# Summing the sample's six expert rows on TensorE from one transfer, and scaling the last rows on VectorE

### What is the reference?

```python
comb = jnp.sum((eidx[..., None] == jnp.arange(N_EXPERTS)) * wts[..., None], axis=-2)
...
a = jax.nn.silu(g) * u * comb[..., None].astype(h.dtype)
routed = jnp.einsum('tef,efd->td', a, p['w_down'])
shared = (jax.nn.silu(h @ p['w_sg']) * (h @ p['w_su'])) @ p['w_sd']
return routed + shared
...
x = x + g2[:, None] * lax.map(lambda hs: moe_ffn(hs, p), h2)
...
y_prompt = rms(xp) * g_final
y_sample = rms(xs) * g_final
```

### What does the change do?

The sample's rows are no longer loaded rank by rank. Its places in `y_rows` are renumbered to 0, 1, 2 and 4, 5, 6, and one transfer brings them in on 128 partitions, two to a token with three rows each. Before the first expert ScalarE lays out the matching weights, TensorE transposes them and ScalarE copies them back (`WTQ`); in the tail TensorE sums all six rows of the sample with three stationary matrices. For prompt tiles 0 and 1 TensorE takes rank 2 as a fourth one, and ScalarE scales rank 1. Tile 3 now has three ranks on TensorE, and GpSimd's addition for that tile is gone. All five last scalings are one vector instruction each. The diff, cut to its core:

```diff
-ON_PE = [(5, 4, 3), (5, 4, 3), (5, 4, 3), (5, 4), (5, 4, 3)]
+ON_PE = [(5, 4, 3, 2), (5, 4, 3, 2), (5, 4, 3), (5, 4, 3)]
...
+            place = lambda k: k + (k >= 3)
             for k in (5, 4, 3, 2, 1):
...
-                    sp.dma_start(YW[k], y_ranks[0:TP, k, :].rearrange("(t p) d -> p t d", p=P)).then_inc(rank_ld[k], 16)
-                    sp.dma_start(YS[k], y_ranks[TP:T, k, :]).then_inc(rank_ld[k], 16)
+                    sp.dma_start(YW[k], y_ranks[0:TP, place(k), :].rearrange("(t p) d -> p t d", p=P)).then_inc(rank_ld[k], 16)
...
+                if t < 4:
+                    sp.dma_start(y_row(t, 0), y_ranks[t * P:t * P + P, 0, :]).then_inc(yb_ld[t], 16)
                 else:
+                    sp.dma_start(YQ, y_rows[TP * YK:T * YK, :].rearrange("(q f) d -> q f d", f=4)[:, 0:3, :]).then_inc(yb_ld[t], 16)
...
-            pool.tensor_tensor(y_row(3, 2), y_row(3, 2), y_row(3, 3), ALU.add).then_inc(third_added, 1)
...
-                if t < 3:
-                    pool.wait_ge(x_scaled, LAM_BASE + t + 1)
-                    pool.wait_ge(gf_ld, 16)
-                    pool.tensor_tensor(X[:, t, :], X[:, t, :], GF, ALU.mult).then_inc(y_ready, 1)
...
             pe.wait_ge(sg_silu, 2)
+            pe.wait_ge(wts_ready, LAM_BASE + 1)
+            for x in range(3):
+                last = pe.transpose(bank[3][:, x * TS:x * TS + TS], WTS[:, x, :], IDENT[0:TS, 0:TS])
+            last.then_inc(wtq_done, 1)
             pe.wait_ge(hg_staged, 1)
             turn_in()
+            pe.wait_ge(wtq_ready, LAM_BASE + 1)
...
+            pe.wait_ge(acc_ready, 1)
+            shared_out(4)
+            pe.wait_ge(yb_ld[4], 16)
+            for x in range(3):
+                for n in range(2):
+                    last = pe.matmul(sd_out(4, n), WTQ[:, x, :], YQ[:, x, 512 * n:512 * n + 512], start=False, stop=(x == 2))
+            last.then_inc(sd_done, 1)
...
             diagonals(0)
+            for x in range(3):
+                for g in range(2):
+                    k = x + 3 * g
+                    ins = act.activation(WTS[:, x, :].rearrange("p (q g) -> p g q", g=2)[:, g, :], IDENT[0:TS, 0:TS], ACT.Copy, scale=W6[0:TS, 4, k:k + 1])
+            ins.then_inc(wts_ready, 1)
+            act.wait_ge(wtq_done, LAM_BASE + 1)
+            act.copy(WTQ.rearrange("p x s -> p (x s)"), bank[3][:, 0:3 * TS]).then_inc(wtq_ready, 1)
...
-            act.wait_ge(rank_ld[3], RANK_IN[3])
-            act.activation(y_row(3, 3), y_row(3, 3), ACT.Copy, scale=W6[:, 3, 3:4]).then_inc(third_scaled, 1)
+            gate_rows(1)
             act.wait_ge(rank_ld[2], RANK_IN[2])
-            first_term(3)
-            first_term(0)
-            gate_rows(1)
-            first_term(1)
-            first_term(2)
+            first_term(2, 2)
+            first_term(3, 2)
             diagonals(2)
+            act.wait_ge(rank_ld[1], RANK_IN[1])
+            first_term(0, 1)
+            first_term(1, 1)
+            act.wait_ge(sd_done, 1)
             diagonals(3)
-            first_term(4)
-            act.wait_ge(sd_done, 1)
-            diagonals(4)
             for t in range(NT):
                 act.wait_ge(fin_x, t + 1)
-                squares(t, y_row(t, 0), sq_done, 2 * NT + t)
-                if t < 3:
-                    act.wait_ge(rs_ready, 2 + NT + t)
-                    act.activation(X[:, t, :], X[:, t, :], ACT.Copy, scale=RS[:, t:t + 1]).then_inc(x_scaled, 1)
+                squares(t, y_row(t, 0) if t < 4 else US, sq_done, 2 * NT + t)
...
+            def routed_sample():
+
+                dve.wait_ge(sd_done, NT)
+                for n in range(2):
+                    s = slice(512 * n, 512 * n + 512)
+                    ins = dve.tensor_tensor(US[:, s], sd_out(4, n), G2[1][0:TS, s], ALU.mult)
+                chain(ins)
+                dve.tensor_tensor(X[0:TS, 4, :], X[0:TS, 4, :], US, ALU.add).then_inc(fin_x, 1)
...
-            for t in range(4):
-                if t < 3:
-                    dve.wait_ge(yb_first, t + 2)
-                else:
-                    dve.wait_ge(third_added, LAM_BASE + 1)
+            for t in (2, 3):
+                dve.wait_ge(yb_first, t - 1)
                 add_rank(t, 1)
-            for t in range(NT):
+            routed(0)
+            dve.wait_ge(gf_ld, 16)
+            for t in range(1, 4):
                 routed(t)
-            dve.wait_ge(gf_ld, 16)
+                finish(t - 1)
+            routed_sample()
             finish(3)
             finish(4)
```

More of the change, by code:

```diff
@@ L228, in build @@
         EJ = at(a_tmp + 4736, TOPK, NE)
-        DIAG = [at(o, n, P) for o, n in ((a_tmp + 4608, 3), (a_tmp + 2048, 3), (a_tmp + 2432, 3), (a_tmp + 2816, 2), (a_tmp + 4608, 3))]
+        DIAG = [at(o, n, P) for o, n in ((a_tmp + 4608, 4), (a_tmp + 2048, 4), (a_tmp + 2560, 3), (a_tmp + 4608, 3))]
+        WTS = at(a_tmp + 3200, 3, P)[0:TS]
+        WTQ = at(a_keep + 1152, 3, TS)
+        YQ = at(a_att + 4096, 3, 2 * D)[:, :, 0:D]
+        US = at(a_tmp, D)[0:TS]
         FREED = {5: 4, 4: 0, 3: 1, 2: 2}
@@ L233, in build @@
         YW[0] = at(gu_base[3], 4, D)
-        YS = {k: DN[j][0:TS, 0, :] for k, j in FREED.items()}
-        YS[1] = DN[3][0:TS, 0, :]
-        YS[0] = at(a_tmp, D)[0:TS]
         def y_row(t, k):
-            if t == 4:
-                return YS[k]
             return DN[(0, 1, 2, 4)[t]][:, 1, :] if k == 1 else YW[k][:, t, :]
@@ L288, in build @@
         rank_ld[1] = in0_ld[1]
-        RANK_IN = {5: 48, 4: 48, 3: 48, 2: 48, 1: 80}
-        third_scaled, third_added, x_scaled, y_late = lam_sum, lam_exp, lam_neg, lam_bc
+        RANK_IN = {5: 32, 4: 32, 3: 32, 2: 32, 1: 80}
+        wts_ready, wtq_done, wtq_ready = lam_sum, lam_exp, lam_neg
         LAM_BASE = 1
@@ L463, in _ @@
                     sp.dma_start(GF, g_final.rearrange("(a n) -> a n", a=1).to_broadcast([P, D])).then_inc(gf_ld, 16)
-                for k in (1, 0) if t == 4 else (0,):
-                    sp.dma_start(y_row(t, k), y_ranks[t * P:t * P + ROWS[t], k, :]).then_inc(yb_ld[t], 16)
+                if t < 4:
+                    sp.dma_start(y_row(t, 0), y_ranks[t * P:t * P + P, 0, :]).then_inc(yb_ld[t], 16)
+                else:
+                    sp.dma_start(YQ, y_rows[TP * YK:T * YK, :].rearrange("(q f) d -> q f d", f=4)[:, 0:3, :]).then_inc(yb_ld[t], 16)
             for t in range(NT):
-                if t < 3:
-                    sp.wait_ge(y_ready, t + 1)
-                else:
-                    sp.wait_ge(y_late, LAM_BASE + t - 2)
+                sp.wait_ge(y_ready, t + 1)
                 r = ROWS[t]
@@ L576, in _ @@
             pool.wait_ge(logit_done, 1)
-            pool.iota(RECI, pattern=[[2 * P * YK, NT], [2, 8]], base=-NONE, channel_multiplier=2 * YK)
+            for g in range(2):
+                pool.iota(RECI[:, :, 3 * g:3 * g + 3], pattern=[[2 * P * YK, NT], [2, 3]], base=8 * g - NONE, channel_multiplier=2 * YK)
             pool.iota(ITEMS, pattern=[[1, IC]], base=0, channel_multiplier=0, allow_small_or_imprecise_dtypes=True)
             chain(pool.iota(PLACES, pattern=[[1, SLOT]], base=0, channel_multiplier=0, allow_small_or_imprecise_dtypes=True))
-            pool.tensor_copy(RECF, RECI).then_inc(rec_ready, 1)
+            pool.tensor_copy(RECF[:, :, 0:6], RECI[:, :, 0:6]).then_inc(rec_ready, 1)
             pool.wait_ge(sidx_ready, 1)
@@ L634, in _ @@
             pool.wait_ge(gathered[1], (pairs + 1) * 16)
-            pool.wait_ge(third_scaled, LAM_BASE + 1)
-            pool.wait_ge(yb_first, 1)
-            pool.tensor_tensor(y_row(3, 2), y_row(3, 2), y_row(3, 3), ALU.add).then_inc(third_added, 1)
+            pool.sem_inc(pool_mark)
             for t in range(NT):
@@ L1215, in routed_out @@
                 last.then_inc(sd_done, 1)
-            for t in range(NT):
+            for t in range(4):
                 if t in (2, 3):
@@ L1220, in _ @@
                     shared_out(t)
-                if t == 4:
-                    pe.wait_ge(acc_ready, 1)
-                    shared_out(4)
                 routed_out(t)
+            pe.wait_ge(acc_ready, 1)
[5 more added lines that the diff above has]
+            last.then_inc(sd_done, 1)
         @block.scalar
@@ L1483, in _, with first_term @@
             act.wait_ge(gu_done, pairs * 2)
-            def first_term(t):
-                acc = y_row(t, 2)
-                act.activation(acc, acc, ACT.Copy, scale=W6[0:ROWS[t], t, 2:3]).then_inc(yb_first, 1)
+            def first_term(t, k):
+                act.activation(y_row(t, k), y_row(t, k), ACT.Copy, scale=W6[:, t, k:k + 1]).then_inc(yb_first, 1)
             def gate_rows(s):
@@ L1987, in finish @@
                 dve.wait_ge(rs_ready, 2 + NT + t)
-                dve.scalar_tensor_tensor(out=X[0:r, t, :], in0=X[0:r, t, :], scalar=RS[0:r, t:t + 1], in1=GF[0:r, :], op0=ALU.mult, op1=ALU.mult).then_inc(y_late, 1)
```

(31 more changed lines are left out.)

### Where does the old version spend its time?

How to read it: one execution, slowest core, us unless ns; L and a number is a source line. 1 busy time by engine, 2 the same in 40 slices (tenths; PEclk the granted TensorE clock), 3 DMA queues, 4 the chain that set the end, 5 groups by cost and what they waited for, 6 DMA issues and landing times.

```text
span 1122.6 us, 19305 instructions
## 1 busy us (share of the span) xinstructions
PE 1049.0 (93%) x6464; PEld 651.3 (58%) x6465; DVE 403.6 (36%) x951; ACT 279.3 (25%) x733; POOL 305.1 (27%) x503
## 2 busy tenths in 40 slices
PE   4999999999998999999999999999999999999890
PEld 1677755556765447765656555656565666666430
DVE  3633301655754227722222212222222222222167
ACT  3200004666654005011111112111111111111242
POOL 1000002003521000523334333333434343434223
PEclk9999999999999999999999999999999999999995
DMA  8722245007840008489989999999999999999941
GB/s 332 288 75 75 76 169 183 1 1 263 289 166 1 1 0 332 176 325 414 350 329 416 414 416 414 415 414 409 391 371 355 411 412 416 411 397 382 315 174 65
DMA packets 80516, 304.31 MB, mean 271 GB/s; under 512 B 13478, under 2 KB 15592, under 8 KB 63064
## 3 DMA queue, kind: packets, MB, share of 16 engines
q1 hardware_dynamic: 63560, 268.26, 61.5%
q0 software_dynamic: 16256, 33.08, 7.8%
q10 hardware_dynamic: 656, 2.36, 0.5%
HBM read 290.26 MB, written 33.82 MB: 289 GB/s over the span
## 4 chain that ended last, share of the span: by engine, by line
PE 57%; DMA 4%; DVE 3%; issue 2%; POOL 1%; ACT 1%; SPq 0%; ACTq 0%; POOLq 0%
PE bank L1133 27%; PE bank L1140 15%; PE bank L1055 5%; PE bank L1126 3%; DMA arena<-in_w_down 2%; PE bank L1145 2%; DMA arena<-y_rows 1%; DVE arena L1993 1%; PE bank L741 1%; PE bank L742 1%; POOL arena L586 1%; PE bank L1184 1%; PE bank L1061 1%; DMA y_rows<-arena 1%; DVE arena L2011 1%
## 5 line engine op out<-in xcount | busy, mean ns | idle before, releaser
L1133 PE MATMUL bank<-arena 128*64 128x256 f32 x2880 | 329.0, 379 | 10.4 <-issue 8.7
L1133 PEld LDWEIGHTS bank<-arena 128*64 128x64 f32 x2880 | 246.2, 137 | 115.9 <-issue 59.9
L1977 DVE COPY arena<-bank 128x512 f32<-128x512 f32 x90 | 62.3, 692 | 326.2 <-PE bank L1126 326.2
L1140 PE MATMUL bank<-arena 128*64 128x512 f32 x728 | 176.3, 601 | 2.4 <-ACT arena L1479 1.5
L1472 ACT COPY arena<-bank 128x128 f32<-128x128 f32 x90 | 23.9, 266 | 405.2 <-PE bank L1145 405.2
L601 POOL DMA_INDIRECT arena<-h_rows,arena x93 | 98.2, 1056 | 82.8 <-POOL arena L598 78.2
L609 POOL DMA_INDIRECT y_rows<-arena x91 | 93.2, 1024 | 85.7 <-POOL arena L606 80.2
L790 PE MATMUL bank<-arena 128*128 128x288 f32 x448 | 108.9, 406 | 0.3 <-DVE arena L1624 0.3
L1971 DVE COPY arena<-bank 128x512 f32<-128x512 f32 x91 | 63.0, 692 | 103.0 <-PE bank L1140 99.8
L790 PEld LDWEIGHTS bank<-arena 128*128 128x128 f32 x448 | 85.0, 190 | 24.5 <-issue 1.1
L1140 PEld LDWEIGHTS bank<-arena 128*64 128x64 f32 x728 | 52.0, 136 | 68.1 <-issue 66.4
(11 more groups left out here) (293 smaller groups left out, 1106.6 us busy)
## 6 DMA issues: line engine op xcount, KB each, us to landing
arena<-in_w_gate SPq DMA_DIRECT2D x64, 1024.0 KB, 13.8
arena<-in_w_up SPq DMA_DIRECT2D x64, 1024.0 KB, 16.9
arena<-in_w_down SPq DMA_DIRECT2D x64, 1024.0 KB, 14.3
arena<-in_w_ada SPq DMA_DIRECT2D x8, 2048.0 KB, 11.2
arena<-in_w_in SPq DMA_DIRECT2D x5, 2048.0 KB, 8.0
arena<-in_w_ada SPq DMA_DIRECT2D x8, 1024.0 KB, 17.9
arena<-y_rows SPq DMA_DIRECT2D x4, 2048.0 KB, 11.0
arena<-in_w_out SPq DMA_DIRECT2D x2, 2048.0 KB, 9.8
```

The costliest lines, as they stand in the source:

```text
L1133: last = pe.matmul(bank[0][n * SLOT:n * SLOT + SLOT, 0:2 * P].rearrange("p (g f) -> p g f", f=P), HGT[:, k % 4, k // 4, :], w[:, :, n * P: ...
L1140: last = pe.matmul(bank[3][n * SLOT:n * SLOT + SLOT, :], AE[:, f, :], DN[j][:, f, 512 * n:512 * n + 512], start=(f == 0), stop=(f == 1))
L1977: dve.tensor_copy(hgt, bank[1][:, :]).then_inc(hgt_ready, 1)
```

### How fast was the old version?

| | us |
|---|---|
| median of 3 runs | 1121.87 (1121.69 to 1123.21) |
| the profiled execution's own time | 1124.38 |
| its span in the profile | 1122.6 |
| busy: TensorE matmul / VectorE / ScalarE / GpSimd | 1049.0 / 403.6 / 279.3 / 305.1 |

### What happened to the run time?

Faster: a run takes 1.0% less time than it did.

| | before | after |
|---|---|---|
| median, us | 1121.78 (4 runs, 1120.82 to 1123.21) | 1109.83 (4 runs, 1108.97 to 1112.23) |
| ratio to before, 95% interval | | 0.9896 [0.9876, 0.9916] |
| the profiled execution's own time / its span | 1124.38 / 1122.6 | 1108.97 / 1107.2 |

What follows compares the result with a forecast made beforehand. The prediction took the vector engine to set the end in the tail: 6.1 and 6.3 us saved, 3.8 us added, net 8.6 us, with rank 1 about 1 us earlier a 9.5 us saving. Forecast 1112.7 us, 8 in 10 between 1110.4 and 1115.4.

Steps and rivals of the forecast that it cites:

- The vector stretch: Tail, from rank 1's landing to the end: 41.5 us of almost only vector work, to lose 8.6 us net.
- additions slowed by GpSimd's multiplication: Tail, vector additions into X: 3.27 us beside GpSimd against 1.22 alone, giving back 2.05 us three times, 6.1 us.
- instructions that leave: Tail, vector engine: rank 1 of tiles 0 and 1, the sample's rank additions and multiplication go, saving 6.3 us.
- that come in: Tail, vector engine: three final scalings at 1.28 us are added, costing 3.8 us.
- The landing of rank 1: Ahead of the tail: four early sample loads go, 1 MB less queued, so rank 1 lands about 1 us earlier.
- The start of the experts: New weight turning falls where ScalarE idles 4.94 us; three small transposes cost TensorE about 0.4 us.
- TensorE in the tail: Three more prompt-tile rank products, 1.7 us each; tile 3 done near 1096 us, just when the vector engine wants it.
- the way to the other side: Tail: waiting for rank 2 lowers TensorE's clock, the vector engine waits 13.6 us, 1126 us; slower given 0.03.

### Why the prediction fell short

The kernel got faster by two mechanisms of like size, and the forecast had sized one of them.

**The vector stretch: right.** The forecast said that the stretch from rank 1's landing to the last scaling would lose 8.6 us: 6.1 us of additions slowed by GpSimd's multiplication, 6.3 us of instructions that leave, 3.8 us that come in. The trace gives 9.03 us, 41.43 to 32.40. By group, the four additions into X went from 11.0 to 4.9 us (-6.1), rank additions from ten to six (-5.2), the sample's multiplication left (-1.2), and final scalings went from two to five (+3.8). That GpSimd's multiplication is what slowed the additions is shown: put back into the changed kernel, with ScalarE's scaling that feeds it and ends before it begins, it brought the additions back to 11.0 us and made the stretch 2.8 us longer. The Trainium skill ("SBUF — State Buffer", section "SBUF: two separate sides") says that VectorE with two SBUF inputs and GpSimd share a port pair that one of them holds for its whole instruction; the trace agrees, an addition that started 0.42 us into a multiplication of 2.60 us took 3.27 us and ended 1.09 us after it, where one alone takes 1.23 us.

**The landing of rank 1: the right direction, the wrong size.** This is the step that failed. The forecast took the four early loads of the sample's rows for 1 MB less in the queue and gave them "about 1 us"; at the 414 GB/s that the engines reach here, even the bytes alone come to 2.5 us. The load's wait ahead of the vector engine, from rank 1's first issue, fell from 15.27 to 9.54 us, 5.7 us; the last expert's scatter fell from 6.91 to 5.79 us as well. Taking the four loads out of the way alone, in the kernel before, cut that wait to 7.36 us. Bytes are not the cause: 1 MB more in two loads onto 128 partitions left the time at 1110.76 us (ratio 0.9889, against 0.9896 for the change itself). The form is: four loads of 256 KB onto 64 partitions ("narrow") took the changed kernel to 1118.62 us (0.9961), and the same count and bytes onto 128 partitions to 1111.76 us (0.9901). While narrow loads were in flight the DMA engines were at a full busy share and moved 209 GB/s in 4 us before the change, where after it they moved 359. The trace before has the sign: the page's slice near the end with the DMA engines in the 9s is at 315 GB/s, where earlier slices in the 9s reach 416, and the four loads of 256 KB landed 19.0 us after their issue in the median, the loads of 2 MB issued just ahead of them after 11.0. Pricing a load by bytes over the best rate assumed that the load itself reaches that rate.

The Trainium skill ("SBUF — State Buffer", section "Door 1: The DMA port swizzle") says that partitions 0 to 63 reach only eight of the sixteen SBUF ports, at half the rate, about 218 GB/s for a long transfer. The 209 GB/s of that stretch fits. With the narrow loads moved to the end, where they run by themselves, the rate was 209 GB/s again, and every packet of that stretch took over 200 ns, 328 in the mean, where packets at 414 GB/s took 161. No run here looks at a single port or loads several rows to each of 64 partitions, so the ports as the reason are argued, not shown. At half rate 1 MB would cost 2.5 us more than at 414 GB/s, whereas the pair of four narrow and four wide loads differs by 5.2 us in the wait for rank 1 (13.86 against 8.62). Narrow loads slow others beside themselves: with the four narrow ones 679 packets of 4 KB took over 200 ns (36%), with the wide ones 110 (6%), and the narrow loads have only 256 packets.

**The start of the experts: the wrong size the other way.** The forecast gave the new transposes 0.4 us. From the end of the shared expert's products to the first gate product it was 1.22 us before (481.57 to 482.79) and 3.06 us after (480.85 to 483.91), 1.8 us more. The transposes are 0.33 us of it; the first gate product stands with 2.15 us of idle time that ended with "issue", not with an engine or a DMA, though ScalarE's copy that TensorE waits for had ended at 481.54. That idle time is 2.11 to 2.15 us in all six traces of kernels with this step, and 0.78 us in the two without it. My reading is that the wait now stands ahead of the register loads of the expert loop, which before ran while TensorE worked through its queue; no run moved that wait. How much of the 1.8 us reaches the end is not shown either: the copy ahead of the last expert's output stands at 1051.63 us before and 1052.07 us after, but also at 1052.21 us in the kernel before with only the loads moved, which has no such step.

**TensorE in the tail: right in that it held nothing up.** The forecast had TensorE finish tile 3 near 1096 us, just in time, with a slower clock as the way to the other side. With rank 2 landed early it did not wait for any rank and finished tile 3 at 1087.7 us, 3.3 us before the vector engine took it up, and its granted clock was 1.00 from 1040 to 1076 us, where before, after an idle 3.31 us for rank 3, it had been 0.69 and 0.89 from 1064 to 1072. The other side is real, though: with the narrow loads back, TensorE waited 5.24 us for rank 2, its clock fell to 0.50, and the end of the kernel hung on its products.

**The sum and the main cause.** Of the 15.4 us between the two traces 9.0 are the shorter vector stretch and 6.4 its earlier start. By time, moving the narrow loads alone gave 7.6 us in the kernel before (1116.60 beside 1124.18 us, ratio 0.9933, by its interval 5 to 10 us), and the change without that gain, the narrow sample loads put back, kept 5.9 us (1118.28 beside 1124.18 us, 0.9945). So the measured 12 us come, roughly half and half, from loads of 64 partitions that no longer hold up the DMA engines, and from vector work that left or is no longer blocked by GpSimd; which half is the larger the runs do not settle. The parts do not add up to 12 exactly, since with the loads back TensorE ends the chain.

### What carries over to other kernels?

Price a transfer by the partitions that it lands on, not by its bytes alone: here loads onto half the partitions kept the DMA engines at a full busy share at half the rate, and all that came behind them queued. Fold a short tile's rows onto 128 partitions (here two partitions to a token, undone by a matrix product that sums them anyway), or issue such loads where nothing urgent follows. And where two engines take turns on one tile, count what the slower one does to the other's instructions before giving it work.

### What was not expected of the hardware?

- Full DMA engines moved 209 GB/s in one stretch and 414 in another, with packets of the same 4 KB; the busy share did not show the difference, the rate and the packets' times did (34% over 200 ns before, 6% after).
- The last scatter and the last gather, small transfers of another queue, were quicker when the narrow loads were gone: the scatter went from 6.91 to 5.79 us in the chain of waits, and ScalarE's wait for the gather from 2.79 to 1.49 us.
- TensorE stood idle ahead of the first gate product for 2.15 us (0.78 us before the change), put down as "issue", though the copy that it newly waits for had ended 2.4 us before that product. That the place of this wait is the cause is not shown.
